# Three token chunks share each loaded weight tile: the chunk loop moved innermost in 33 dense units of a decoder layer

## The chip, the cores and the metric

One NeuronCore of a Trainium2 chip runs the whole program. TensorE does the matrix products (a weight load, shown as PEld, and a matmul, shown as PE, are separate records), VectorE (DVE), ScalarE (ACT) and GpSimd (POOL) do the rest, SyncE (SP) issues most transfers. The metric is the device time of one execution in microseconds; lower is better.

## The reference

One layer of a hybrid decoder for a prompt of 1024 tokens and 8 new tokens of other sequences, model width 1024:

```
h = rms_norm(x, norm1_g);  z = h @ w_in          # 1024 -> 3*1024 + 1024 + 2*256 + 2*1024
cb, cc, ch, q, k, v, ga, gb = split(z)
y_conv = (cb * short_conv(cc * ch)) @ w_conv_out
y_attn = sliding_window_attention(q, k, v) @ w_attn_out
x = x + (sigmoid(ga) * y_conv + sigmoid(gb) * y_attn) @ w_o
x = x + hierarchical_moe(rms_norm(x, norm2_g))    # 32 experts, two for each token
```

All data are float32.

## The kernel before, in words

The tokens (1024 + 8 = 1032 = T) lie along the free dimension and are cut into three chunks of 344 columns (CH). A dense product is cut into *units*: one unit makes 128 output channels for all 1032 tokens. Its inner dimension of 1024 is eight steps (KT = 8, index k). To keep float32 accuracy, each operand is held as a high part and a rest (`w_hi`, `w_lo`, `h_hi`, `h_lo`), and one step is three matmuls: high weights by high data, high weights by data's rest, weights' rest by high data. The weights stand still in the array (the stationary operand, 128x128), the tokens stream through (the moving operand, 344 columns). A unit is therefore 3 chunks x 8 steps x 3 products = 72 matmuls. In the kernel before, `unit_chunk` finishes one chunk (24 matmuls into one PSUM bank) before the next chunk begins; chunk c has bank c (`DN = bank[0:3]`).

The stages, in order of the program: stage A (10 units: q and k of two head groups, `units_a`; the five units of t = 0 have the relative-position bias rows interleaved, `bias_head`; the five of t = 1 are a loop of their own), V (the values, 9 token tiles), stage B (24 units of the convolution inputs, interleaved with attention), stage C (32 units, `unit_c`, numbered n = 0 to 31: the two gates, the attention projection from `o_hi`/`o_lo`, the convolution projection from `a_hi`/`a_lo`), D (the output projection, `step_d`, and the router), E (the 32 experts, gate, up and down products).

Around a unit, all order is by semaphores counted. SP loads a unit's weights into one of two or three slots once the unit that used the slot has ended (`chunk_done`); ACT copies the high part (`split_hi`), DVE subtracts it (`split_lo`, which gives `lo_ready`), PE waits for `lo_ready`. After each chunk PE counts `chunk_done`; ACT reads a gate chunk through a sigmoid (`gate_chunk`, counts `gate_out`), DVE reads a q, k or projection chunk (`units_a`, `projected`, `conv_projected`, counts `chunk_out`), and PE waits for one of these two before it writes the same bank again, one unit later. Units n = 0 to 3 of stage C also carry the attention of the 8 new tokens (`caches`); n = 4 starts as `o_lo_done` counts up, n = 18 as `a_lo_done` does.

Of the kernel before, what the change touches and what calls it, by code (L numbers as in the profile page):

```python
# [24 lines left out]
ALU = mybir.AluOpType  # L25
# [5 lines left out]
KT = D // P  # L31
# [75 lines left out]
def program(nc, x_prompt, x_sample, cache_conv, cache_k, cache_v, norm1_g, w_in, conv_w, w_conv_out,  # L107
# [11 lines left out]
    with ExitStack() as ctx:  # L119
# [182 lines left out]

        bank = [ctx.enter_context(nc.psum_tensor(f"bank{i}", [P, 512], F32)) for i in range(8)]
        DN, SCB, PTB, OB = bank[0:3], bank[3:5], bank[5], bank[6:8]
        KCB = [bank[3], bank[4], bank[5], bank[7]]
        gates2 = [[gate[:, CH * c:CH * c + CH] for c in range(3)], [gate_b[c][:, :] for c in range(3)]]
        ident = tab[:, C_ID:C_ID + P]
# [410 lines left out]
        def _(pe):  # L718
# [11 lines left out]
            def unit_chunk(slot, xh, xl, c, ready=None):  # L730
# [2 lines left out]
                split_product(DN[c][:, 0:CH], [((xh[:, k, cols], xl[:, k, cols]), (w_hi[:, slot, k, :], w_lo[:, slot, k, :]))  # L733
                                               for k in range(KT)], ready).then_inc(chunk_done, 1)

            pe.wait_ge(tab_loaded, 16)
            pe.wait_ge(cols_loaded, 48)
            pe.transpose(bank[7][:, 0:40], rows40[0:40, :], ident[0:40, 0:40]).then_inc(start_psum, 1)
# [156 lines left out]
            def caches(c):  # L895
# [44 lines left out]
                if c == 7:  # L940
# [18 lines left out]
            unit_c(2 * KT, 1, h_hi, h_lo, None, KT)  # L959
            unit_c(2 * KT + 1, 0, h_hi, h_lo, KT + 1, None)  # L960
            unit_c(2 * KT + 2, 1, a_hi, a_lo, KT + 2, None, ready=a_lo_done)
            unit_c(2 * KT + 3, 0, h_hi, h_lo, None, KT + 1)
            with pe.Fori(1, KT - 2) as j:
                unit_c(j * 2 + (2 * KT + 2), 1, a_hi, a_lo, j + (KT + 2), None)
                unit_c(j * 2 + (2 * KT + 3), 0, h_hi, h_lo, None, j + (KT + 1))
            unit_c(4 * KT - 2, 1, a_hi, a_lo, 2 * KT, None)
            unit_c(4 * KT - 1, 0, a_hi, a_lo, None, 2 * KT - 1)


            def rank(n, par, rows):  # L970
# [189 lines left out]
        def _(act):  # L1160
# [99 lines left out]
            store_o(1, KT - 1)  # L1260


            def gate_chunk(c, n, dst):

                act.wait_ge(chunk_done, n * 3 + (111 + c + 1))
                A.activation(dst, DN[c][:, 0:CH], ACT.Sigmoid).then_inc(gate_out, 1)

            def mix_of(j):
                return mix[:, bass.ds(j, 1), :].rearrange("p a t -> p (a t)")
# [36 lines left out]

            def conv_gate(n, par):
                for c in range(3):
                    gate_chunk(c, n, gates2[par][c])

            split_hi(0, 22)
            conv_gate(16, 0)
# [5 lines left out]

            a_split(0, 4)
            split_hi(1, 22)  # L1320
            gate_chunk(0, 17, gates2[1][0])
            a_split(4, 6)
            gate_chunk(1, 17, gates2[1][1])
            a_split(6, 8)
            gate_chunk(2, 17, gates2[1][2])
# [161 lines left out]
        def _(dve):  # L1487
# [48 lines left out]
            def units_a(t, first):  # L1536
                for i in range(5):
                    split_lo(t * 5 + (i + 1), (1, 2, 0, 1, 0)[i])
                    for c in range(3):
                        dve.wait_ge(chunk_done, t * 15 + (3 * i + c + 1))  # L1540
                        dst = q_sb[:, bass.ds(t * 4 + i, 1), CH * c:CH * c + CH] if i < 4 else k_sb[:, bass.ds(t, 1), CH * c:CH * c + CH]
                        V.tensor_copy(dst, DN[c][:, 0:CH].unsqueeze(1)).then_inc(chunk_out, 1)
                        if first and (i or c):
                            keep_bias(3 * i + c - 1)

# [206 lines left out]
            def projected(n, j):  # L1752

                for c in range(3):
                    cols = slice(CH * c, CH * c + CH)
                    dve.wait_ge(chunk_done, n * 3 + (111 + c + 1))
                    m = mix[:, bass.ds(j, 1), cols].rearrange("p a t -> p (a t)")
                    V.tensor_tensor(m, m, DN[c][:, 0:CH], ALU.mult).then_inc(chunk_out, 1)

            for n in range(AHEAD, 2 * AHEAD):  # L1760
                split_lo(U_C + n + 1, n % 2)
                projected(n, n - AHEAD)

            def conv_projected(n, j, par, after=None):

                for c in range(3):
                    g = gates2[par][c]
                    dve.wait_ge(chunk_done, n * 3 + (111 + c + 1))
                    m = mix[:, bass.ds(j, 1), CH * c:CH * c + CH].rearrange("p a t -> p (a t)")
                    step.after(V.tensor_tensor(g, g, DN[c][:, 0:CH], ALU.mult))  # L1770
                    V.tensor_tensor(m, m, g, ALU.add).then_inc(chunk_out, 1)
                    if after is not None:
                        after(c)

            with dve.Fori(AHEAD, KT) as jj:
                split_lo(jj * 2 + (U_C + 1), 0)
                split_lo(jj * 2 + (U_C + 2), 1)
                projected(jj * 2 + 1, jj)
            split_lo(U_C + 17, 0)
            for k in range(KT):  # L1780
                if k == 4:
# [308 lines left out]
```

## Time and profile before

| what | value |
| --- | --- |
| median of 3 runs | 1684.39 us (1683.79 to 1686.82) |
| span of the profiled execution | 1682.9 us |
| PE busy | 1613.2 us, 96% of the span, 9427 matmuls |
| PEld busy | 1470.9 us, 87%, 9427 weight loads |
| DVE, ACT, POOL busy | 1104.4, 845.3, 231.8 us |
| stage A, units of t = 1 | 100.7 to 157.4 us of the span |
| stage C, units n = 4 to 31 | 605.9 to 923.7 us of the span |

The profiled execution has only its span, from the first to the last instruction; the three runs are timed apart from it, and their median is 1.5 us longer. Matmul records overlap, so PE's busy time is no measure of how full the array is: the distance from one matmul's start to the next one's is.

### The profile page before, as it was taken

To read this page: it belongs to the slowest core of one execution; us is meant where nothing else is said; L and a number is where in the kernel's file an instruction comes from. 1 tells how busy PE (TensorE), PEld (TensorE's weight loads), DVE (VectorE), ACT (ScalarE), POOL (GpSimd) and SP (SyncE) were. 2 spreads that over 40 slices of the span, in tenths; PEclk is the share of its full clock that TensorE was granted. 3 is DMA by queue.
4 is the path that set the end of the run, shared out by engine and by line. 5 is a ranking of instruction groups with operands and counts; after the bars stand their busy time and mean duration, and the time that the engine had idled before them with its cause. 6 is when DMAs were issued, how large, how long until landed. Compare 5 with 4: busy or idle time off the path is not lost.

```text
span 1682.9 us, 26202 instructions
## 1 busy us (share of the span) xinstructions
PE 1613.2 (96%) x9427; PEld 1470.9 (87%) x9427; DVE 1104.4 (66%) x1967; ACT 845.3 (50%) x1234; POOL 231.8 (14%) x245
## 2 busy tenths in 40 slices
PE   5999999999999999999999999799999999999992
PEld 4999999999999999999999887688888888877781
DVE  5332588888887232114214676898998998888893
ACT  6011366666665321112112211678878778778783
POOL 1111011110110000000000111322122122232310
PEclk9999999999999999999999999799999999999996
DMA  5252111111112111131113712999999999999966
GB/s 151 72 137 79 55 51 51 50 49 39 50 50 88 30 39 50 50 137 52 50 50 126 291 71 82 357 393 379 370 377 376 380 375 379 369 373 370 361 222 224
DMA packets 131857, 305.30 MB, mean 181 GB/s; under 512 B 30404, under 2 KB 92080, under 8 KB 106936
## 3 DMA queue, kind: packets, MB, share of 16 engines
q1 hardware_dynamic: 115415, 267.76, 43.3%
q0 software_dynamic: 16384, 36.76, 7.5%
q8 instruction: 37, 0.61, 0.2%
q14 instruction: 21, 0.16, 0.0%
HBM read 282.81 MB, written 40.41 MB: 192 GB/s over the span
## 4 chain that ended last, share of the span: by engine, by line
PE 88%; DMA 6%; DVE 3%; issue 1%; ACT 1%; SPq 0%; DVEq 0%; POOLq 0%; ACTq 0%
PE bank L725 10%; PE bank L727 9%; PE bank L726 9%; PE bank L1071 8%; PE bank L1059 6%; PE bank L1061 6%; PE bank L1060 6%; PE bank L871 5%; PE bank L873 5%; PE bank L872 5%; DMA e_raw<-in_w_e_gate_dram 5%; PE bank L1019 2%; PE bank L1021 2%; PE bank L1023 2%; PE bank L832 2%; PE bank L1048 1%
## 5 line engine op out<-in xcount | busy, mean ns | idle before, releaser
L1967 DVE TENSOR_TENSOR e_lo<-e_raw,e_hi 128x2048 fp32r<-128x2048 f32 x192 | 433.4, 2288 | 55.4 <-ACT e_hi L1378 52.5
L1378 ACT ACTIVATE e_hi<-e_raw 128x2048 fp32r<-128x2048 f32 x192 | 364.5, 1920 | 50.0 <-DMA e_raw<-in_w_e_gate_dram 20.0
L1167 ACT ACTIVATE w_hi<-w_raw 128x1024 fp32r<-128x1024 f32 x68 | 71.6, 1054 | 325.5 <-DMA w_raw<-in_w_in_dram 182.2
L1493 DVE TENSOR_TENSOR w_lo<-w_raw,w_hi 128x1024 fp32r<-128x1024 f32 x68 | 83.2, 1223 | 203.4 <-ACT w_hi L1167 203.4
L1059 PE MATMUL bank<-e_hi,xT_hi 128*128 128x512 f32 x512 | 205.4, 401 | 3.4 <-DVE xT_lo L1978 3.4
L725 PE MATMUL bank<-h_hi,w_hi 128*128 128x344 f32 x624 | 202.5, 324 | 1.1 <-DVE h_lo L1512 1.1
L1061 PE MATMUL bank<-e_hi,xT_lo 128*128 128x512 f32 x512 | 201.5, 394 | 0.0
L1060 PE MATMUL bank<-e_lo,xT_hi 128*128 128x512 f32 x512 | 201.3, 393 | 0.0
L726 PE MATMUL bank<-h_lo,w_hi 128*128 128x344 f32 x624 | 199.6, 320 | 0.0
L727 PE MATMUL bank<-h_hi,w_lo 128*128 128x344 f32 x624 | 199.6, 320 | 0.0
L871 PE MATMUL bank<-h_hi,w_hi 128*128 128x344 f32 x576 | 190.2, 330 | 0.0
L873 PE MATMUL bank<-h_hi,w_lo 128*128 128x344 f32 x576 | 184.2, 320 | 0.0
L872 PE MATMUL bank<-h_lo,w_hi 128*128 128x344 f32 x576 | 184.1, 320 | 0.0
L725 PEld LDWEIGHTS bank<-h_hi,w_hi 128*128 128x128 f32 x624 | 117.8, 189 | 5.0 <-issue 3.5
L1059 PEld LDWEIGHTS bank<-e_hi,xT_hi 128*128 128x128 f32 x512 | 96.2, 188 | 26.6 <-issue 6.2
L727 PEld LDWEIGHTS bank<-h_hi,w_lo 128*128 128x128 f32 x624 | 117.8, 189 | 0.0
L726 PEld LDWEIGHTS bank<-h_lo,w_hi 128*128 128x128 f32 x624 | 117.6, 188 | 0.0
L1061 PEld LDWEIGHTS bank<-e_hi,xT_lo 128*128 128x128 f32 x512 | 96.1, 188 | 22.9
L1060 PEld LDWEIGHTS bank<-e_lo,xT_hi 128*128 128x128 f32 x512 | 96.2, 188 | 20.6
L872 PEld LDWEIGHTS bank<-h_lo,w_hi 128*128 128x128 f32 x576 | 108.7, 189 | 0.0
L871 PEld LDWEIGHTS bank<-h_hi,w_hi 128*128 128x128 f32 x576 | 108.5, 188 | 0.0
L873 PEld LDWEIGHTS bank<-h_hi,w_lo 128*128 128x128 f32 x576 | 108.2, 188 | 0.0
(351 smaller groups left out, 3164.3 us busy)
## 6 DMA issues: line engine op xcount, KB each, us to landing
e_raw<-in_w_e_gate_dram SPq DMA_DIRECT2D x64, 1024.0 KB, 19.9
e_raw<-in_w_e_up_dram SPq DMA_DIRECT2D x64, 1024.0 KB, 21.1
e_raw<-in_w_e_down_dram SPq DMA_DIRECT2D x64, 1024.0 KB, 21.6
w_raw<-in_w_in_dram SPq DMA_DIRECT2D x104, 256.0 KB, 3.3
a_spill<-y_sb POOLq DMA_DIRECT2D x8, 516.0 KB, 4.0
a_raw<-a_spill SPq DMA_DIRECT2D x2, 2064.0 KB, 12.9
x_tok<-in_x_prompt_dram SPq DMA_DIRECT2D x4, 1024.0 KB, 10.7
w_raw<-in_w_attn_out_dram SPq DMA_DIRECT2D x32, 128.0 KB, 3.0
```

The costliest lines, as they stand in the source:

```text
L725: pe.matmul(out, wh, xh, start=i == 0, stop=False)
L726: pe.matmul(out, wh, xl, start=False, stop=False)
L727: mm = pe.matmul(out, wl, xh, start=False, stop=i == len(pairs) - 1)
L871: pe.matmul(DN[c][:, 0:CH], w_hi[:, (s + 1) % 3, k, :], h_hi[:, k, cols], start=k == 0, stop=False)
L872: pe.matmul(DN[c][:, 0:CH], w_hi[:, (s + 1) % 3, k, :], h_lo[:, k, cols], start=False, stop=False)
L873: mm = pe.matmul(DN[c][:, 0:CH], w_lo[:, (s + 1) % 3, k, :], h_hi[:, k, cols], start=False, stop=k == KT - 1)
L1059: pe.matmul(out, xT_hi[:, par, kk, :], wh, start=kk == 0, stop=False)
L1060: pe.matmul(out, xT_hi[:, par, kk, :], wl, start=False, stop=False)
L1061: mm = pe.matmul(out, xT_lo[:, par, kk, :], wh, start=False, stop=kk == KT - 1)
L1071: mm = pe.matmul(bank[first_bank + x][:, :], a[:, kk, :], w[:, 1024 * k + 512 * x:1024 * k + 512 * x + 512], start=st, stop=kk == 3 and a ...
L1378: A.activation(e_hi[:, slot % 4, :], e_raw[slot][:, :], ACT.Copy).then_inc(e_hi_done, 1)
L1967: V.tensor_tensor(e_lo[slot][:, :], e_raw[slot][:, :], e_hi[:, slot % 4, :].bitcast(F32), ALU.subtract).then_inc(e_lo_done, 1)
```

## The change

In 32 units (the five of stage A's t = 1, and n = 4 to 30 of stage C) a new function, `unit_wide`, makes the chunk the innermost loop: for each step k and each of the three products, the same stationary tile is named for chunks 0, 1 and 2 in turn, into three banks. The three chunks of a unit so end together, at its last three matmuls. Units alternate between two sets of banks, 0 to 2 and 3 to 5 (`SETS`). The 33rd unit (n = 31) keeps the old order in the second set. PE's waits ahead of a unit are rewritten: it waits once, for all that was in the set two units before. The readers on ACT and DVE take the bank from `SETS`; their order is the same as before, and so is that of SP. The two waits at the entries of V and D are renumbered for the new banks.

```diff
+        SETS = [bank[0:3], bank[3:6]]
...
+            def unit_wide(banks, slot, xh, xl, ready=None):
+
+                for k in range(KT):
+                    if ready is not None:
+                        pe.wait_ge(ready, k + 1)
+                    for w, x, first, last in ((w_hi, xh, k == 0, False), (w_hi, xl, False, False), (w_lo, xh, False, k == KT - 1)):
+                        for c in range(3):
+                            mm = pe.matmul(banks[c][:, 0:CH], w[:, slot, k, :], x[:, k, CH * c:CH * c + CH], start=first, stop=last)
+                            if last:
+                                mm.then_inc(chunk_done, 1)
...
+                    if not first:
+                        if i == 0:
+                            pe.wait_ge(bias_row_done, HEADS)
+                        pe.wait_ge(chunk_out, u * 3 - 3)
+                        unit_wide(SETS[(i + 1) % 2], (0, 1, 2, 0, 1)[i], h_hi, h_lo)
+                        continue
...
-                pe.wait_ge(chunk_out, 30 + n - 2)
+                pe.wait_ge(chunk_out, 30 + n - 2 if n > 2 else 27)
...
+            def unit_w(n, half, slot, xh, xl, freed, ready=None):
+
+                pe.wait_ge(lo_ready, n + (U_C + 1))
+                for signal, count in freed:
+                    pe.wait_ge(signal, count)
+                unit_wide(SETS[half], slot, xh, xl, ready)
+
...
-                unit_c(n, 1 - n % 2, o_hi, o_lo, AHEAD if n == AHEAD else None, n - AHEAD, ready=o_lo_done if n == AHEAD else None)
+                unit_w(n, n % 2, 1 - n % 2, o_hi, o_lo, [(gate_out, 12)] if n < 6 else [(chunk_out, 3 * n + 96)],
+                       ready=o_lo_done if n == AHEAD else None)
             with pe.Fori(AHEAD, KT) as j:
-                unit_c(j * 2, 1, h_hi, h_lo, None, j)
-                unit_c(j * 2 + 1, 0, o_hi, o_lo, j + 1, None)
+                unit_w(j * 2, 0, 1, h_hi, h_lo, [(gate_out, j * 3), (chunk_out, j * 3 + 108)])
+                unit_w(j * 2 + 1, 1, 0, o_hi, o_lo, [(chunk_out, j * 3 + 111)])
...
-                    pe.wait_ge(chunk_out, 158 + n)
+                    pe.wait_ge(chunk_out, 156 + n)
```

PE at the start of unit n = 4 of stage C. The tile behind `bank` is the moving data, the one after it the stationary weights. Before:

```order
L725 MATMUL bank0<-o_hi_53,w_hi_88 128x344 [waits o_lo_done,gate_out,lo_ready]
L726 MATMUL bank0<-o_lo_52,w_hi_88 128x344
L727 MATMUL bank0<-o_hi_53,w_lo_89 128x344
L725 MATMUL bank0<-o_hi_53,w_hi_88 128x344 [waits o_lo_done]
L726 MATMUL bank0<-o_lo_52,w_hi_88 128x344
L727 MATMUL bank0<-o_hi_53,w_lo_89 128x344
```

After, the same unit:

```order
L744 MATMUL bank0<-o_hi_53,w_hi_88 128x344 [waits o_lo_done,gate_out,lo_ready]
L744 MATMUL bank1<-o_hi_53,w_hi_88 128x344
L744 MATMUL bank2<-o_hi_53,w_hi_88 128x344
L744 MATMUL bank0<-o_lo_52,w_hi_88 128x344
L744 MATMUL bank1<-o_lo_52,w_hi_88 128x344
L744 MATMUL bank2<-o_lo_52,w_hi_88 128x344
L744 MATMUL bank0<-o_hi_53,w_lo_89 128x344
L744 MATMUL bank1<-o_hi_53,w_lo_89 128x344
L744 MATMUL bank2<-o_hi_53,w_lo_89 128x344
L744 MATMUL bank0<-o_hi_53,w_hi_88 128x344 [waits o_lo_done]
```

A step of k was three matmuls into one bank and is nine into three banks; six neighbours in a row now have the same stationary tile, where two had; the number of matmuls is the same.

PE from the last bias rows of stage A to the first unit of t = 1 (`relb_hi` and `relb_lo` are the bias product's operands). Before:

```order
L765 MATMUL bank6<-hot_r_122,relb_hi_105 128x384 [waits bias_row_done]
L765 MATMUL bank6<-hot_r_122,relb_lo_106 128x384
L789 MATMUL bank7<-hot_119,relc_118 128x129
L791 MATMUL bank7<-tab_93,hist_rows_120 128x16 x8
L793 UNCONDITIONAL_BRANCH
L725 MATMUL bank0<-h_hi_49,w_hi_88 128x344 [waits chunk_out,lo_ready]
```

After:

```order
L777 MATMUL bank6<-hot_r_122,relb_hi_105 128x384 [waits bias_row_done]
L777 MATMUL bank6<-hot_r_122,relb_lo_106 128x384
L807 MATMUL bank7<-hot_119,relc_118 128x129
L809 MATMUL bank7<-tab_93,hist_rows_120 128x16 x8
L811 UNCONDITIONAL_BRANCH
L744 MATMUL bank3<-h_hi_49,w_hi_88 128x344 [waits chunk_out,bias_row_done,lo_ready]
L744 MATMUL bank4<-h_hi_49,w_hi_88 128x344
```

The first unit of t = 1 now writes banks 3 to 5, which the bias rows used, and waits until DVE has copied the last of them.

## Rows read from the trace of the kernel before

**Rows 1.** The page, parts 1 and 2: PE and weight loads, granted clock.

```profile
PE 1613.2 (96%) x9427; PEld 1470.9 (87%) x9427; DVE 1104.4 (66%) x1967; ACT 845.3 (50%) x1234; POOL 231.8 (14%) x245
...
PEclk9999999999999999999999999799999999999996
```

**Rows 2.** The page, part 4: shares of the chain that ended last.

```profile
PE 88%; DMA 6%; DVE 3%; issue 1%; ACT 1%; SPq 0%; DVEq 0%; POOLq 0%; ACTq 0%
```

**Rows 3.** Timeline of PE (start us, us): chunk starts of unit 8, then unit 9.

```profile
652.07 0.32 PE L725 MATMUL bank<-h_hi,w_hi 128*128 128x344 f32 x1
...
655.84 0.33 PE L725 MATMUL bank<-h_hi,w_hi 128*128 128x344 f32 x1
...
659.62 0.32 PE L725 MATMUL bank<-h_hi,w_hi 128*128 128x344 f32 x1
...
663.39 0.32 PE L725 MATMUL bank<-o_hi,w_hi 128*128 128x344 f32 x1
```

**Rows 4.** The page, part 5: groups of one line (busy us, mean ns).

```profile
L725 PE MATMUL bank<-h_hi,w_hi 128*128 128x344 f32 x624 | 202.5, 324 | 1.1 <-DVE h_lo L1512 1.1
...
L726 PE MATMUL bank<-h_lo,w_hi 128*128 128x344 f32 x624 | 199.6, 320 | 0.0
L727 PE MATMUL bank<-h_hi,w_lo 128*128 128x344 f32 x624 | 199.6, 320 | 0.0
...
L726 PEld LDWEIGHTS bank<-h_lo,w_hi 128*128 128x128 f32 x624 | 117.6, 188 | 0.0
```

**Rows 5.** Timeline of PE in D: eight matmuls from first to last row.

```profile
934.96 0.62 PE L1019 MATMUL bank<-wo_hi,mix_hi 128*128 128x512 f32 x2
...
936.78 0.62 PE L1021 MATMUL bank<-wo_lo,mix_hi 128*128 128x512 f32 x2
```

**Rows 6.** Timeline of PE in E, gate product: twelve matmuls into one bank.

```profile
1300.19 0.39 PE L1059 MATMUL bank<-e_hi,xT_hi 128*128 128x512 f32 x1
...
1302.97 0.39 PE L1059 MATMUL bank<-e_hi,xT_hi 128*128 128x512 f32 x1
```

**Rows 7.** Timeline of PE in unit 3, at half the granted clock: seven matmuls.

```profile
589.86 0.49 PE L726 MATMUL bank<-h_lo,w_hi 128*128 128x344 f32 x1
...
591.87 0.49 PE L727 MATMUL bank<-h_hi,w_lo 128*128 128x344 f32 x1
```

**Rows 8.** Timeline, all engines, at the start of t = 1.

```profile
99.30 1.49 DVE L1548 COPY bias_row<-bank 128x384 f32<-128x384 f32 x3
...
100.70 0.43 PE L725 MATMUL bank<-h_hi,w_hi 128*128 128x344 f32 x1
```

**Rows 9.** Timeline, all engines, from stage A to V.

```profile
157.62 0.52 DVE L1542 COPY k_sb<-bank 128x344 f32<-128x344 f32 x1 [3.26 <-PE bank L727]
158.05 1.22 DVE L1493 TENSOR_TENSOR w_lo<-w_raw,w_hi 128x1024 fp32r<-128x1024 f32 x1
...
159.32 0.38 PE L803 MATMUL bank<-w_hi,h_hi 128*128 128x256 f32 x1 [1.74 <-DVE w_lo L1493]
```

**Rows 10.** Timeline, all engines, at unit n = 4: its first and second chunk.

```profile
605.90 0.32 PE L725 MATMUL bank<-o_hi,w_hi 128*128 128x344 f32 x1
...
606.10 0.46 ACT L1266 ACTIVATE mix<-bank 128x344 f32<-128x344 f32 x1 [0.48 <-PE bank L727]
...
607.55 2.38 DVE L1750 TENSOR_TENSOR o_lo<-q_sb,o_hi 128x1032 fp32r<-128x1032 f32 x2 [0.44 <-ACT o_hi L1292]
...
610.57 0.32 PE L725 MATMUL bank<-o_hi,w_hi 128*128 128x344 f32 x1
```

**Rows 11.** Timeline of ACT and DVE in units 13 and 14.

```profile
712.79 1.06 ACT L1167 ACTIVATE w_hi<-w_raw 128x1024 fp32r<-128x1024 f32 x1 [3.37 <-DMA w_raw<-in_w_in_dram]
...
726.79 1.23 DVE L1493 TENSOR_TENSOR w_lo<-w_raw,w_hi 128x1024 fp32r<-128x1024 f32 x1 [5.98 <-ACT w_hi L1167]
```

**Rows 12.** Timeline, all engines, from unit n = 31 to D.

```profile
920.62 1.22 DVE L1803 TENSOR_TENSOR mix_lo<-mix,mix_hi 128x1024 fp32r<-128x1024 f32 x1 [0.95 <-ACT mix_hi L1344]
...
923.75 0.63 PE L1019 MATMUL bank<-wo_hi,mix_hi 128*128 128x512 f32 x2
```

More of the change, by code:

```diff
@@ L953, in _ @@
             for n in range(AHEAD, 2 * AHEAD):
-                unit_c(n, 1 - n % 2, o_hi, o_lo, AHEAD if n == AHEAD else None, n - AHEAD, ready=o_lo_done if n == AHEAD else None)
+                unit_w(n, n % 2, 1 - n % 2, o_hi, o_lo, [(gate_out, 12)] if n < 6 else [(chunk_out, 3 * n + 96)],
+                       ready=o_lo_done if n == AHEAD else None)
             with pe.Fori(AHEAD, KT) as j:
-                unit_c(j * 2, 1, h_hi, h_lo, None, j)
-                unit_c(j * 2 + 1, 0, o_hi, o_lo, j + 1, None)
[L959 to L962, printed above, removed]
-            with pe.Fori(1, KT - 2) as j:
[L964 to L967, printed above, removed]
+                unit_w(j * 2, 0, 1, h_hi, h_lo, [(gate_out, j * 3), (chunk_out, j * 3 + 108)])
+                unit_w(j * 2 + 1, 1, 0, o_hi, o_lo, [(chunk_out, j * 3 + 111)])
+            unit_w(2 * KT, 0, 1, h_hi, h_lo, [(gate_out, 24)])
+            unit_w(2 * KT + 1, 1, 0, h_hi, h_lo, [(chunk_out, 135)])
+            unit_w(2 * KT + 2, 0, 1, a_hi, a_lo, [(gate_out, 27)], ready=a_lo_done)
+            unit_w(2 * KT + 3, 1, 0, h_hi, h_lo, [(gate_out, 30)])
+            with pe.Fori(1, KT - 2) as j:
+                unit_w(j * 2 + (2 * KT + 2), 0, 1, a_hi, a_lo, [(chunk_out, j * 3 + 135)])
+                unit_w(j * 2 + (2 * KT + 3), 1, 0, h_hi, h_lo, [(gate_out, j * 3 + 30)])
+            unit_w(4 * KT - 2, 0, 1, a_hi, a_lo, [(chunk_out, 153)])
+            pe.wait_ge(lo_ready, U_C + 4 * KT)
+            pe.wait_ge(gate_out, 48)
+            for c in range(3):
+                cols = slice(CH * c, CH * c + CH)
+                split_product(SETS[1][c][:, 0:CH], [((a_hi[:, k, cols], a_lo[:, k, cols]), (w_hi[:, 0, k, :], w_lo[:, 0, k, :]))
+                                                    for k in range(KT)]).then_inc(chunk_done, 1)
             def rank(n, par, rows):
@@ L1260, in _, with gate_chunk @@
             store_o(1, KT - 1)
-            def gate_chunk(c, n, dst):
+            def gate_chunk(c, n, dst, half=0):
                 act.wait_ge(chunk_done, n * 3 + (111 + c + 1))
-                A.activation(dst, DN[c][:, 0:CH], ACT.Sigmoid).then_inc(gate_out, 1)
+                A.activation(dst, SETS[half][c][:, 0:CH], ACT.Sigmoid).then_inc(gate_out, 1)
             def mix_of(j):
@@ L1308, in conv_gate @@
                 for c in range(3):
-                    gate_chunk(c, n, gates2[par][c])
+                    gate_chunk(c, n, gates2[par][c], 0 if isinstance(n, int) and n == 16 else 1)
             split_hi(0, 22)
@@ L1320, in _ @@
             split_hi(1, 22)
-            gate_chunk(0, 17, gates2[1][0])
+            gate_chunk(0, 17, gates2[1][0], 1)
             a_split(4, 6)
-            gate_chunk(1, 17, gates2[1][1])
+            gate_chunk(1, 17, gates2[1][1], 1)
             a_split(6, 8)
-            gate_chunk(2, 17, gates2[1][2])
+            gate_chunk(2, 17, gates2[1][2], 1)
             with act.Fori(0, (KT - 2) // 2) as i:
@@ L1541, in units_a @@
                         dst = q_sb[:, bass.ds(t * 4 + i, 1), CH * c:CH * c + CH] if i < 4 else k_sb[:, bass.ds(t, 1), CH * c:CH * c + CH]
-                        V.tensor_copy(dst, DN[c][:, 0:CH].unsqueeze(1)).then_inc(chunk_out, 1)
+                        src = (DN if first else SETS[(i + 1) % 2])[c][:, 0:CH]
+                        V.tensor_copy(dst, src.unsqueeze(1)).then_inc(chunk_out, 1)
                         if first and (i or c):
@@ L1750, in _, with projected @@
                 V.tensor_tensor(o_lo[:, k, :], q_sb[:, k, :], o_hi[:, k, :].bitcast(F32), ALU.subtract).then_inc(o_lo_done, 1)
-            def projected(n, j):
+            def projected(n, j, half):
                 for c in range(3):
@@ L1757, in projected @@
                     m = mix[:, bass.ds(j, 1), cols].rearrange("p a t -> p (a t)")
-                    V.tensor_tensor(m, m, DN[c][:, 0:CH], ALU.mult).then_inc(chunk_out, 1)
+                    V.tensor_tensor(m, m, SETS[half][c][:, 0:CH], ALU.mult).then_inc(chunk_out, 1)
             for n in range(AHEAD, 2 * AHEAD):
                 split_lo(U_C + n + 1, n % 2)
-                projected(n, n - AHEAD)
+                projected(n, n - AHEAD, n % 2)
             def conv_projected(n, j, par, after=None):
@@ L1769, in conv_projected @@
                     m = mix[:, bass.ds(j, 1), CH * c:CH * c + CH].rearrange("p a t -> p (a t)")
-                    step.after(V.tensor_tensor(g, g, DN[c][:, 0:CH], ALU.mult))
+                    step.after(V.tensor_tensor(g, g, SETS[1 if isinstance(n, int) and n == 31 else 0][c][:, 0:CH], ALU.mult))
                     V.tensor_tensor(m, m, g, ALU.add).then_inc(chunk_out, 1)
@@ L1777, in _ @@
                 split_lo(jj * 2 + (U_C + 2), 1)
-                projected(jj * 2 + 1, jj)
+                projected(jj * 2 + 1, jj, 1)
             split_lo(U_C + 17, 0)
```

## Prediction

> **What bounds the kernel now.** I read the page's busy times first, then the chain that ended last, then the affected stage on PE's timeline. PE has something in flight 96% of the span, with one weight load for each matmul (9427 of both), at full granted clock in nearly every slice [rows 1]; the chain that ended last is PE for 88% [rows 2]. So a gain must shorten PE's own stream, and time saved on DVE or ACT is worth nothing here. How full that stream is shows in distances between starts. Unit 8 of stage C begins at 652.07 and unit 9 at 663.39: 11.32 us for 72 matmuls, 0.157 us each, without a pause [rows 3]. The 32 units that are rewritten are 32 x 72 = 2304 matmuls, some 362 us of the 1682.9.
>
> What is in 0.157 us? At the half clock (1.2 GHz) seven matmuls of 344 columns take 591.87 - 589.86 = 2.01 us, 0.287 each [rows 7]; 344 columns at 1.2 GHz are 0.287 us, so one column takes one clock. At 2.4 GHz, the full one, 344 columns are 0.143 us, and a matmul here has 14 ns left over. That remainder is all that a better order of the same matmuls can win: 2304 x 14 ns = 32 us, if it went entirely.
>
> **The change part by part.**
>
> *Reuse of the stationary tile.* Nothing is removed: as many matmuls, of the same shape, are named. Reuse pays only if a tile that is named again costs less. The kernel before has that case in every step: L725 and L726 have the same `w_hi` tile, L727 has another. The second use shows its own 188 ns load, 624 for 624, and matmul means are 320 ns for the repeat and 320 ns for the change of tile [rows 4] (L725's 324 hold the chunk starts and the stalls of the start). Stage D goes further: L1019 and L1021 have the same `mix_hi` tile four times in a row, in two banks alternately, and eight matmuls take 936.78 - 934.96 = 1.82 us, 0.2275 each [rows 5]; 512 columns at 2.4 GHz are 0.213, so 14 ns are left there too. Same remainder with a repeated tile and a new one, in one bank and in two: I take **0 us** for reuse. The gate product of E, one bank, reads 2.78 us for twelve, 0.232 each [rows 6], 4 ns more than D; it runs while the expert weights stream in and both other engines work, so I don't put this down to the bank, but it is the bound on the good side: 2304 x 4 ns = **-9 us**.
>
> Of this the Trainium skill, TensorE: Matmul & The Clock Gate, Part 2 (step 1), says that splitting the load from the matmul lets you load once and multiply repeatedly, and its section on the back-to-back issue gap gives N / 2.4 + 2.5 ns at full clock, 146 ns for 344 columns (estimate from that page); by it, with loads gone from 56 of a unit's 72 matmuls, the change would bring 1792 x 11 ns = 20 us. The trace of before shows a load for every matmul, so it doesn't bear that out for this kernel's data type.
>
> *Chunk starts.* Chunks of unit 8 take 3.77, 3.78 and 3.77 us [rows 3], against 24 x 0.157 = 3.77. A start of a chunk (waits, next bank, next columns) costs at most 10 ns. Two of three starts in a unit go: between 0 and 32 x 20 ns; I take half the 0.02 us by which the unit exceeds 72 x 0.157, with rounding: **-0.3 us**.
>
> *Three results at once.* They are read after the unit's end instead of during it. For a set to come free PE waits on the unit before last, so the readers have a whole unit, 11.3 us; a DVE read takes 0.52 [rows 9], an ACT read 0.46 [rows 10], three of either under 1.6 us; in the convolution part each chunk has two DVE operations, some 3.2 us. What stands behind them in those queues is the split of later weights. Those wait for transfers: ACT idles 3.37 us before its copy and DVE 5.98 us before the subtraction [rows 11], more than the two late reads that are newly ahead of them (1.0 us; without that cover PE would wait that long at each unit). Loads start at the ends of units, as before: SP's counts are all multiples of three there. **0 us.**
>
> *Entry of t = 1.* PE now waits until DVE has copied the last bias row. The three copies end at 99.30 + 1.49 = 100.79, PE started at 100.70 [rows 8]; with 0.05 us from DVE's end to PE's start (159.27 to 159.32, [rows 9]) it starts at 100.84: **+0.14 us**.
>
> *Entry of V.* V needs a weight split (158.05) which on DVE stands behind the last read of stage A (157.62) [rows 9]. Now three reads stand there, the first two matmuls earlier: 157.31 + 3 x 0.43 (the distance of read and split) = 158.60, so V starts later by **+0.55 us**.
>
> *Unit n = 4.* PE waits for the third gate of unit 3 instead of the first. That sigmoid ends at 606.10 + 0.46 = 606.56, so the unit starts at 606.61 and not at 605.90: **+0.71 us**. On the other hand its first chunk took 610.57 - 605.90 = 4.67 us instead of 3.77, since it caught up with `o_lo` [rows 10]. Now a step lasts nine matmuls (1.41 us): step 6 comes 54 matmuls after the start, at 615.1, and the last `o_lo` ends at 609.93 [rows 10]. That stall goes: **-0.90 us**. Unit 18 meets `a_lo` with yet more room.
>
> *Exit to D.* The reads of units 30 and 31 run over wo's splits on DVE; by the queue's order `mix_lo` for D's first tile shifts from 921.84 by less than 0.3 us, and D's first matmul is at 923.75 [rows 12]. **0 us**, with 1.9 us of cover; D's later tiles have more.
>
> Sum: -0.3 + 0.14 + 0.55 + 0.71 - 0.90 = +0.2 us on a span of 1682.9. The median of the runs is 1684.39, 1.5 us above that span, so I forecast **1684.5 us**, no change. What a measurement here can tell is about 0.2%, 3.4 us, or 1.5 ns on each of the 2304 matmuls.
>
> **Rivals.**
>
> *Matmuls get cheaper.* Either alternation of banks or the reload of the tile that already stands there trims the 14 ns. For it: E's one-bank row is 4 ns above D's two-bank row, -9 us, 1675 us; at the far end loads of a standing tile cost nothing, 1792 x 14 ns = -25 us, 1659 us. Against it: [rows 4], and that unit 8 with one bank already stands at D's remainder. 0.14, nearly all of it at the near end. That the change doesn't do what it says, no load saved, is my forecast itself.
>
> *Matmuls get dearer.* Every matmul goes to another bank and other columns than the one before. For it: the second chunk's 3.78 us against 3.77, up to 10 ns for one such step; c0 to c1 and c1 to c2 would then be paid at two of three matmuls: 1536 x 10 ns = +15 us, 1700 us. Against it: D changes bank and columns at every matmul and has the same 14 ns. It decides from 1.5 ns each. 0.08.
>
> *Results in a heap.* If a unit's reads do hold up a weight split, every unit starts late; 0.11 us at each of 32 units is enough, 1.0 us (two late reads with no cover) would give +32 us, 1716 us. Against it: the 3.37 and 5.98 us of idle time [rows 11]. 0.03.
>
> *The clock.* If the order made PE pause between groups so that the granted clock fell to 1.2 GHz, a matmul would take 0.287 us [rows 7]: 2304 x 0.130 = +300 us, 1984 us. D alternates banks with the full clock kept [rows 1, 5]. 0.01. The same page, section on a second failure mode by PSUM-queue cycling, warns of this for cycling through banks; no stretch of this trace shows it.
>
> **Numbers.** No change has 0.74: 1684.5, by its own terms 1682 to 1687. The range reaches down to the bank gain and a little past the run spread above: 1676 to 1690. Faster by over 0.2%: 0.14; slower: 0.12; within: 0.74.
>
> **What would show it.** In the changed profile: as many loads as matmuls; starts 0.157 us apart inside a wide unit and 11.3 us from unit to unit; V's first matmul 2.3 us after the last of stage A (1.74 idle before); about 0.7 us before unit n = 4 and no stall inside; no PE idle time at later units. I am wrong if starts come closer than 0.155 us (a repeated tile or another bank is cheaper after all), if they are over 0.159 apart, or if PE waits at the seams of units for `w_lo`.

## The result and the profile after

| | median us | runs | ratio to the kernel before |
| --- | --- | --- | --- |
| before | 1684.52 (1683.23 to 1686.82) | 8 | |
| changed | 1689.26 (1685.97 to 1691.47) | 8 | 1.0023, 95% interval 1.0013 to 1.0033 |

The changed kernel is slower by 0.23%. The interval lies wholly above 1 and has the bound of 0.2% inside it, so it is a small loss, on the line that I had drawn for "no change": the point is just beyond it, on the side to which I gave 0.12, and the interval can't decide between the two. The time is 4.8 us above the number and above the 1682 to 1687 that I gave for no change by its own terms; it is inside the range by the margin at its upper end. The profiled execution of the changed kernel is the shortest of its eight (1685.97 us, span 1684.4, clock 0.986; the spans of the others are 1685.5 to 1689.9), so its span says less than its distances.

The page of the changed kernel, parts 1, 2 and 4 (busy us, share, instructions; granted clock in 40 slices; shares of the chain that ended last):

```profile
PE 1612.2 (96%) x9427; PEld 1470.0 (87%) x9427; DVE 1101.8 (65%) x1967; ACT 843.9 (50%) x1234; POOL 229.9 (14%) x245
...
PEclk9999999999999999999999999899999999999996
...
PE 84%; DMA 9%; DVE 3%; issue 1%; ACT 1%; POOL 0%; SPq 0%; DVEq 0%; POOLq 0%; ACTq 0%
```

As many loads as matmuls, as before [rows 1]: no load was saved, so the chunks name the same weight tile but share no load of it. (The title counts 33 units; 32 have the new order, as the 33rd, n = 31, keeps the old one.) Part 5 of the page, the new line's three products (busy us, mean ns, idle time):

```profile
L744 PE MATMUL bank<-h_hi,w_hi 128*128 128x344 f32 x408 | 86.6, 321 | 0.1
L744 PE MATMUL bank<-h_lo,w_hi 128*128 128x344 f32 x408 | 86.5, 320 | 0.0
L744 PE MATMUL bank<-h_hi,w_lo 128*128 128x344 f32 x408 | 86.2, 320 | 0.0
```

PE does not wait at the seams of units (0.1 us in 17 units; [rows 4] had means of 320 and 324). But the distance of starts grew. PE's timeline, the start of unit 5, of unit 8 (three groups of three matmuls and the next one) and of unit 30:

```profile
617.97 0.32 PE L744 MATMUL bank<-o_hi,w_hi 128*128 128x344 f32 x1
...
652.07 0.64 PE L744 MATMUL bank<-h_hi,w_hi 128*128 128x344 f32 x3
652.54 0.66 PE L744 MATMUL bank<-h_lo,w_hi 128*128 128x344 f32 x3
653.03 0.63 PE L744 MATMUL bank<-h_hi,w_lo 128*128 128x344 f32 x3
653.50 0.32 PE L744 MATMUL bank<-h_hi,w_hi 128*128 128x344 f32 x1
...
902.13 0.32 PE L744 MATMUL bank<-a_hi,w_hi 128*128 128x344 f32 x1
```

From 617.97 to 902.13 are 25 units: 284.16 / 25 = 11.366 us each, where [rows 3] have 11.32. That is 0.65 ns more for a matmul, and 0.047 us for a unit. It is not spread evenly: of a unit's first nine matmuls the second group of three takes 0.49 us, the first and the third 0.47, in every wide unit of stage C from unit 5 on, and the eight steps of such a unit take between 1.41 and 1.44 us, the first the longest.

The seams. First the start of t = 1, the last small matmuls of the bias part and the first of the unit; the first row is the kernel before's, whose unit starts at 100.70 [rows 8]:

```profile
100.11 0.66 PE L791 MATMUL bank<-tab,hist_rows 16*128 16x16 f32 x8
...
100.47 0.66 PE L809 MATMUL bank<-tab,hist_rows 16*128 16x16 f32 x8
...
101.25 0.72 PE L744 MATMUL bank<-h_hi,w_hi 128*128 128x344 f32 x3
```

The changed kernel, all engines from stage A to V, and at unit n = 4:

```profile
157.69 0.63 PE L744 MATMUL bank<-h_hi,w_lo 128*128 128x344 f32 x3
158.05 1.36 DVE L1574 COPY k_sb<-bank 128x344 f32<-128x344 f32 x3 [4.86 <-PE bank L744]
...
159.32 1.21 DVE L1524 TENSOR_TENSOR w_lo<-w_raw,w_hi 128x1024 fp32r<-128x1024 f32 x1
...
160.59 0.38 PE L821 MATMUL bank<-w_hi,h_hi 128*128 128x256 f32 x1 [2.27 <-DVE w_lo L1524]
...
605.62 0.32 PE L728 MATMUL bank<-h_hi,w_lo 128*128 128x344 f32 x1
605.97 0.46 ACT L1297 ACTIVATE mix<-bank 128x344 f32<-128x344 f32 x1 [0.49 <-PE bank L728]
606.53 0.72 PE L744 MATMUL bank<-o_hi,w_hi 128*128 128x344 f32 x3 [0.59 <-issue]
```

Three reads now stand before `w_lo`, and PE idles 2.27 us before V instead of 1.74 [rows 9]: +0.53. Unit 4 starts 0.56 us after ACT's last gate read begins, where it had started 0.20 us ahead of it [rows 10]: +0.76. Then it takes 617.97 - 606.53 = 11.44 us; before, it took 4.67 + 2 x 3.77 = 12.21 [rows 3, 10]: -0.77. At the start of t = 1 it is 0.32 us from the start of the last of the eight small matmuls of the bias part to the first of the unit, and 0.14 in the kernel before: +0.18.

The structure thus accounts for 30 x 0.047 (unit 4 is counted apart, and the first unit of t = 1 took 11.44 us in both kernels) + 0.18 + 0.53 + 0.76 - 0.77 = **+2.1 us**. Over the timed runs of the two kernels for which the span is recorded (90 before, 19 changed) the mean span is 1684.05 and 1687.63 us, +3.6. The rest I put down to the clock, which has two levels here: span x 2 x (1 - mean granted clock) is the time at 1.2 GHz, 54.1 us before and 57.6 after on average, 3.5 us more (standard error 1.1 us, from the scatter of the runs). About half of that is lost: **+1.7 us** (0.6). 2.1 + 1.7 = 3.8, against 3.6 measured. The first term is read from distances that repeat; the second is an estimate from means and carries their error.

### The profile page after: what moved, and what is told of

Read it like the earlier page. It is cut to its first block, busy times and chain, and to the rows that moved or that the text cites. A ratio compares the mean times of both kernels' runs of the same rounds, so it can differ in the third digit from the quotient of the medians.

```text
span 1684.4 us, 26179 instructions
## 1 busy us (share of the span) xinstructions
PE 1612.2 (96%) x9427; PEld 1470.0 (87%) x9427; DVE 1101.8 (65%) x1967; ACT 843.9 (50%) x1234; POOL 229.9 (14%) x245
## 4 chain that ended last, share of the span: by engine, by line
PE 84%; DMA 9%; DVE 3%; issue 1%; ACT 1%; POOL 0%; SPq 0%; DVEq 0%; POOLq 0%; ACTq 0%
PE bank L744 21%; PE bank L1102 8%; PE bank L1090 6%; PE bank L1092 5%; PE bank L1091 5%; PE bank L889 5%; PE bank L891 5%; PE bank L890 5%; DMA e_raw<-in_w_e_gate_dram 5%; PE bank L726 2%; PE bank L728 2%; PE bank L727 2%; PE bank L1050 2%; PE bank L1052 2%; PE bank L1054 2%; PE bank L850 2%
## 5 line engine op out<-in xcount | busy, mean ns | idle before, releaser
L1999 DVE TENSOR_TENSOR e_lo<-e_raw,e_hi 128x2048 fp32r<-128x2048 f32 x192 | 433.1, 2287 | 55.7 <-ACT e_hi L1409 52.9
L889 PE MATMUL bank<-h_hi,w_hi 128*128 128x344 f32 x576 | 190.2, 330 | 0.0
L891 PE MATMUL bank<-h_hi,w_lo 128*128 128x344 f32 x576 | 184.2, 320 | 0.0
L890 PE MATMUL bank<-h_lo,w_hi 128*128 128x344 f32 x576 | 184.1, 320 | 0.0
L890 PEld LDWEIGHTS bank<-h_lo,w_hi 128*128 128x128 f32 x576 | 108.7, 189 | 0.0
L889 PEld LDWEIGHTS bank<-h_hi,w_hi 128*128 128x128 f32 x576 | 108.5, 188 | 0.0
L891 PEld LDWEIGHTS bank<-h_hi,w_lo 128*128 128x128 f32 x576 | 108.2, 188 | 0.0
L1246 ACT ACTIVATE probs<-probs,negm 128x256 f32<-128x256 f32 (+1 forms) x128 | 62.4, 488 | 83.2 <-DVE sinkd L1676 83.1
L744 PE MATMUL bank<-h_hi,w_hi 128*128 128x344 f32 x408 | 86.6, 321 | 0.1
L744 PE MATMUL bank<-h_lo,w_hi 128*128 128x344 f32 x408 | 86.5, 320 | 0.0
L744 PE MATMUL bank<-h_hi,w_lo 128*128 128x344 f32 x408 | 86.2, 320 | 0.0
L1102 PE MATMUL bank<-e_hi,aT_hi 128*128 128x512 f32 x248 | 79.6, 402 | 0.0
L652 POOL DMA_INDIRECT summed_rows<-y_out,gidx x31 | 55.0, 1775 | 175.5 <-ACT y_out L1439 155.5
```

The costliest lines, as they stand in the source:

```text
L744: mm = pe.matmul(banks[c][:, 0:CH], w[:, slot, k, :], x[:, k, CH * c:CH * c + CH], start=first, stop=last)
L889: pe.matmul(DN[c][:, 0:CH], w_hi[:, (s + 1) % 3, k, :], h_hi[:, k, cols], start=k == 0, stop=False)
L890: pe.matmul(DN[c][:, 0:CH], w_hi[:, (s + 1) % 3, k, :], h_lo[:, k, cols], start=False, stop=False)
L891: mm = pe.matmul(DN[c][:, 0:CH], w_lo[:, (s + 1) % 3, k, :], h_hi[:, k, cols], start=False, stop=k == KT - 1)
L1102: mm = pe.matmul(bank[first_bank + x][:, :], a[:, kk, :], w[:, 1024 * k + 512 * x:1024 * k + 512 * x + 512], start=st, stop=kk == 3 and a ...
L1999: V.tensor_tensor(e_lo[slot][:, :], e_raw[slot][:, :], e_hi[:, slot % 4, :].bitcast(F32), ALU.subtract).then_inc(e_lo_done, 1)
```

## The experiments

My theory after the result: the loss is the longer distance of matmuls in the new order, and the entry of V. The rival: the sets and waits, that is, the new waits and the late reads hold PE up and the order is free. Medians, with as many runs as stand behind them:

| kernel | median us | runs | ratio, 95% interval | one unit, us |
| --- | --- | --- | --- | --- |
| before again | 1685.68 | 11 | 0.9999 (0.9991 to 1.0008) | 11.320 |
| changed again | 1689.42 | 11 | 1.0023 (1.0014 to 1.0031) | 11.366 |
| old order in the new sets | 1686.28 | 11 | 1.0000 (0.9991 to 1.0009) | 11.320 |
| chunk loop in the middle | 1684.81 | 12 | 0.9991 (0.9982 to 1.0000) | 11.280 |
| changed, V's split first | 1685.36 | 11 | 0.9999 (0.9990 to 1.0007) | 11.366 |
| before, V's split first | 1682.80 | 12 | 0.9983 (0.9975 to 0.9992) | 11.320 |
| middle loop, V's split first | 1682.00 | 12 | 0.9978 (0.9969 to 0.9986) | 11.280 |
| the same, both other seams undone | 1682.10 | 10 | 0.9977 (0.9968 to 0.9987) | 11.280 |
| tiles mixed | 1684.62 | 1 | | 11.366 |
| no repeat, in the kernel before | 1683.36 | 1 | | 11.320 |
| columns reversed | 1687.65 | 1 | | 11.300 |
| one set | 1746.64 | 1 | | mostly 12.5 to 14.8 |

The unit is the distance of starts from one whole unit to the next in stage C's profile. For the kernels with one run only the distances in the trace count; their times lie within the spread of single runs, but for the last.

**Both kernels again.**

> The kernel before, unchanged, as a measure of how far one program differs from itself. Theory 1 (the changed kernel is slower by its own instructions: a pitch of 157.9 ns instead of 157.2 in the wide units, +1.5 us, and later starts at the entries of t = 1, V and unit 4, about +0.9 us net; the rest is the length of the half-clock stretches, which differs from execution to execution): ratio 1.000 within 0.1%, and the spans of the runs fall as the mean granted clock rises, some 5 us for 0.006. Rival (the measured 0.23% is nothing but which executions had long half-clock stretches): runs of this kernel spread as wide as 1684 to 1691 us and reach the changed kernel's median.

> The changed kernel, unchanged. Theory 1: ratio 1.0015 to 1.003; in the trace units of 11.37 us again, V 2.4 us after stage A; at equal mean clock its span is 2 to 3 us above that of the kernel before. Rival (only the half-clock stretches): ratio falls to within 0.1% of 1, and at equal clock the spans are equal.

The difference came back in a second set of runs, 1.0023 with an interval that again excludes 1.

**Which part: order, or sets and waits.** The first kernel keeps the sets, the waits and the readers of the change, and puts the chunk outermost again; the second puts it in the middle:

```diff
-                for k in range(KT):
-                    if ready is not None:
-                        pe.wait_ge(ready, k + 1)
-                    for w, x, first, last in (...):
-                        for c in range(3):
+                for c in range(3):
+                    for k in range(KT):
+                        if ready is not None and c == 0:
+                            pe.wait_ge(ready, k + 1)
+                        for w, x, first, last in (...):
```

> The changed kernel with its bank sets and its waits, but each unit again chunk by chunk (the chunk loop outermost, the stationary tile named for one chunk at a time). Theory 1: units of 11.32 us, the V entry back at 1.7 us of idle PE, the wait of about 0.7 us ahead of unit 4 stays and the 0.9 us stall inside its first chunk returns; so +0.9 us on the kernel before, ratio 1.0005. Theory 2 (the new waits and sets are what costs, not the loop order): ratio stays at 1.002. Theory 3 (a tile that stands already is cheaper to load, hidden in the changed kernel by something else): slower than the changed kernel.

```diff
-                    for w, x, first, last in (...):
-                        for c in range(3):
+                    for c in range(3):
+                        for w, x, first, last in (...):
```

> The changed kernel with the chunk loop in the middle: for each step k and each chunk the three products, so that the bank changes after three matmuls and not after each, and the stationary tile is repeated only once in three as in the kernel before. If the change of bank and columns at every matmul makes the 0.65 ns of pitch: units fall to 11.32 to 11.34 us, 1.0 to 1.5 us less than the changed kernel; the V entry stays at 2.3 us. If the place of the three ends (all at the unit's end, reads together) makes it: units stay at 11.37 us. If repeats of a tile saved anything: units longer than 11.37 us.

Old order in the new sets: units of 11.320 us, idle time before V as in the kernel before, no loss. V's first matmul and the starts of units 4, 5 and 30 in this run:

```profile
162.53 0.39 PE L821 MATMUL bank<-w_hi,h_hi 128*128 128x256 f32 x1 [1.74 <-DVE w_lo L1524]
...
608.45 0.40 PE L744 MATMUL bank<-o_hi,w_hi 128*128 128x344 f32 x1 [0.59 <-issue]
...
619.90 0.32 PE L744 MATMUL bank<-o_hi,w_hi 128*128 128x344 f32 x1
...
902.90 0.32 PE L744 MATMUL bank<-a_hi,w_hi 128*128 128x344 f32 x1
```

283.00 / 25 = 11.320 us. So two sets with waits on the unit before last cost nothing that can be measured except at the seams; the rival falls. One expectation failed: unit 4 takes 11.45 us here and not 12.2. Its stall does not return in the old order, since the unit starts as late as in the changed kernel and `o_lo` has had that much longer to get ready. The loop in the middle, with eight times as many changes of bank as the kernel before, has the *shortest* units, shorter than the 11.32 to 11.34 us that I expected (V's first matmul, then the starts of units 5 and 30):

```profile
160.81 0.39 PE L821 MATMUL bank<-w_hi,h_hi 128*128 128x256 f32 x1 [1.74 <-DVE w_lo L1524]
...
621.00 0.32 PE L744 MATMUL bank<-o_hi,w_hi 128*128 128x344 f32 x1
...
903.00 0.32 PE L744 MATMUL bank<-a_hi,w_hi 128*128 128x344 f32 x1
```

282.00 / 25 = 11.280 us, 156.7 ns for a matmul, 0.040 us below the old order. That V would still idle as in the changed kernel was wrong: its chunks end 0.47 us apart, so two reads are done when the third result comes, and the idle time before V, 1.74 us, is that of the kernel before [rows 9]. The first unit of t = 1 ran partly at half clock in both of these profiles (below).

**What in the order.** Three kernels. In the first each of the changed kernel's three neighbours takes another product, so that seven of a step's nine matmuls have another stationary tile than the one before them, where the changed kernel has two, with banks and columns as in the changed kernel. In the second, the kernel before, the middle and last product are exchanged, so that the one repeat of a step goes. In the third the columns go down while the banks still go up, except in each unit's last three matmuls:

```diff
+                            w, x = ((w_hi, xh), (w_hi, xl), (w_lo, xh))[(s + c) % 3]
```

> The changed kernel with the nine matmuls of a step in another order: the bank still changes at every matmul, but the three products go round with the chunks, so that the stationary tile is another one than at the matmul before in five or six of nine and not in two of nine. If a repeated tile saves anything, units grow over 11.37 us, by up to 32 x 14 ns = 0.45 us; if repeats are worth nothing, they stay at 11.3 to 11.4 us.

```diff
-                    pe.matmul(out, wh, xl, start=False, stop=False)
-                    mm = pe.matmul(out, wl, xh, start=False, stop=i == len(pairs) - 1)
+                    pe.matmul(out, wl, xh, start=False, stop=False)
+                    mm = pe.matmul(out, wh, xl, start=False, stop=i == len(pairs) - 1)
```

> The kernel before with the second and third product of a step exchanged, in every unit of its chunk-by-chunk form: high weights, rest of the weights, high weights. The stationary tile is now another one at every matmul, where one in three was a repeat. If a repeat saves anything, units grow over 11.32 us (by 24 x 14 ns = 0.34 us if it saved the whole remainder); if nothing, 11.32 us.

```diff
-        SETS = [bank[0:3], bank[3:6]]
+        SETS = [[bank[2], bank[1], bank[0]], [bank[5], bank[4], bank[3]]]
...
-                        for c in range(3):
+                        for c in (0, 1, 2) if last else (2, 1, 0):
```

> As the changed kernel, but within each step and product the three chunks are taken in the order 2, 1, 0 (the last group of a unit in the order 0, 1, 2, so that the counting stays), and the bank of a chunk is mirrored: chunk 0 has bank 2 (or 5), chunk 2 bank 0 (or 3). So the banks are written in ascending order as in the changed kernel, while the moving columns go downwards. Theory A, the change of bank sets the distance of matmuls: unit length 11.367 us, the same distances position by position as the changed kernel (162, 172 and 168 ns at the third to fifth). Theory B, the place of the moving columns sets it: the distances change, and a unit is shorter or longer than 11.367 by 0.02 us or more. Span of the profiled execution 1684 to 1690 us either way.

PE's timeline, starts of units 5 and 30. Tiles mixed:

```profile
617.72 0.32 PE L746 MATMUL bank<-o_hi,w_hi 128*128 128x344 f32 x1
...
901.88 0.32 PE L746 MATMUL bank<-a_hi,w_hi 128*128 128x344 f32 x1
```

No repeat, in the kernel before:

```profile
618.01 0.32 PE L725 MATMUL bank<-o_hi,w_hi 128*128 128x344 f32 x1
...
901.01 0.32 PE L725 MATMUL bank<-a_hi,w_hi 128*128 128x344 f32 x1
```

Columns reversed (the second start of a group is that of unit 8, as in the changed kernel's rows above):

```profile
618.78 0.32 PE L744 MATMUL bank<-o_hi,w_hi 128*128 128x344 f32 x1
...
652.68 0.62 PE L744 MATMUL bank<-h_hi,w_hi 128*128 128x344 f32 x3
653.14 0.64 PE L744 MATMUL bank<-h_lo,w_hi 128*128 128x344 f32 x3
653.62 0.64 PE L744 MATMUL bank<-h_hi,w_lo 128*128 128x344 f32 x3
654.09 0.32 PE L744 MATMUL bank<-h_hi,w_hi 128*128 128x344 f32 x1
...
901.28 0.32 PE L744 MATMUL bank<-a_hi,w_hi 128*128 128x344 f32 x1
```

Mixed: 284.16 us for 25 units, to the last digit that of the changed kernel; inside the units, too, each of the 72 starts is at the same distance from the unit's first as there, to 1 ns. No repeat: 283.00, that of [rows 3] (25 x 11.32). A repeated stationary tile is thus worth nothing in either order, and its loss costs nothing. Reversed: 282.50, 11.300 each, with other distances inside the first nine (0.46, 0.48, 0.47 where the changed kernel has 0.47, 0.49, 0.47). So the distance does not hang on the sequence of banks alone; the sequence of moving columns, or how both go together, is in it. It is not the number of changes either: 3 changes of chunk in a unit give 11.320, 24 give 11.280, 72 give 11.366 or 11.300. What the rule is stays open; no run changes the order of the banks and keeps that of the columns.

**The entry of V.** In three kernels DVE's split for V is moved ahead of the last three reads of stage A; PE's count for it is the same:

```diff
+                    if not first and i == 4:
+                        split_lo(U_V + 1, 2)
...
-            split_lo(U_V + 1, 2)
```

> The changed kernel, with V's second weight split moved on DVE ahead of the reads of stage A's last unit, so that V needn't wait for them. By structure V's 2.43 us of idle PE go, so 2.4 us less than the changed kernel. Theory 1a (the longer pause at V's entry also brings on the extra half-clock stretches of the changed kernel, whose runs have 57.5 us at half clock on the mean against 54.4 before): half-clock time returns to 54.5 or less and the ratio to the kernel before falls to 0.9995 to 1.000. Theory 1b (the extra half-clock time arises elsewhere or is chance): ratio 1.0008, half-clock time stays at 57.

> The kernel before with the same move of V's second weight split. Its pause of 1.9 us at V's entry goes: ratio 0.9989 if nothing else moves; 0.998 if the half-clock stretch that some executions have there goes as well.

> The version with the chunk loop in the middle and V's second weight split moved: units of 11.28 us instead of 11.32 (-1.3 us), no pause at V (-1.9 us), unit 4's stalls as in the changed kernel: 3.1 us less than the kernel before, ratio 0.998; with the V half-clock stretch gone 0.997. If it isn't faster than the kernel before, the sum of these terms isn't what sets the time.

The changed kernel with this move, DVE and PE around V:

```profile
155.84 1.23 DVE L1524 TENSOR_TENSOR w_lo<-w_raw,w_hi 128x1024 fp32r<-128x1024 f32 x1 [1.45 <-ACT w_hi L1198]
...
159.03 0.63 PE L744 MATMUL bank<-h_hi,w_lo 128*128 128x344 f32 x3
...
159.38 0.94 DVE L1576 COPY k_sb<-bank 128x344 f32<-128x344 f32 x2 [2.32 <-PE bank L744]
159.49 0.28 PE L821 MATMUL bank<-w_hi,h_hi 128*128 128x256 f32 x1
```

The idle time is gone. By the distance of starts, from the last matmul of stage A to V's first, the move takes 2.43 us out of the changed kernel (2.59 to 0.16) and 1.90 out of the kernel before (2.06 to 0.16); these are more than the 2.27 and 1.74 us of idle time, since matmul records overlap. The medians fell by 4.1 us (1689.42 to 1685.36, each beside runs of the kernel before that agree to 0.3 us) and by 2.9 (1685.68 to 1682.80). The surplus of 1.7 and 1.0 us is no larger than the uncertainty of these differences (2.0 and 1.4 us), so it is likely and not shown. The time at half clock fell with it, from 57.6 to 55.7 us (1.3 us is one standard error here) and from 54.1 to 52.4 (0.6); half of that is 0.9 and 0.8. My two theories for the changed kernel differ in this: the ratio is what 1a said, but 55.7 us lies between 1a's 54.5 and 1b's 57. With the loop in the middle and this move, 1682.00 us: the order and the seam together, and faster than both kernels of the change. Against the kernel before with the move alone (1682.80) the intervals overlap.

**The second set, and the last two seams.** One set: both sets are banks 0 to 2 and PE waits for the readers of the unit just before, so that the heap of results has no cover. Seams: in the best kernel t = 1 starts in banks 0 to 2 and no longer waits for the bias rows in its first unit, and unit 4 waits for the gates chunk by chunk.

```diff
-        SETS = [bank[0:3], bank[3:6]]
+        SETS = [bank[0:3], bank[0:3]]
...
-                        pe.wait_ge(chunk_out, u * 3 - 3)
+                        pe.wait_ge(chunk_out, u * 3)
```

> The changed kernel with one set of three banks instead of two, and PE's waits put on the reads of the unit just before. It shows what the second set hides: after each unit PE waits for three reads. By the reads' durations (0.46 to 0.52 us each, two operations each in the convolution part, 0.3 us until the first starts) 1.6 to 3.5 us for each of 31 units, 60 to 80 us in all, 1750 us; more if PE's pauses bring the clock down.

```diff
+                        if k == 0 and freed is not None:
+                            freed(c)
...
-                        unit_wide(SETS[(i + 1) % 2], (0, 1, 2, 0, 1)[i], h_hi, h_lo)
+                        unit_wide(SETS[i % 2], (0, 1, 2, 0, 1)[i], h_hi, h_lo,
+                                  freed=lambda c, u=u, i=i: pe.wait_ge(chunk_out, u * 3 + (c - 2)) if i == 0 else None)
```

> The chunk loop in the middle, V's weight split moved, and the two other late starts taken away: the units of t = 1 begin in banks 0 to 2, so that the first one needn't wait for the last bias row, and unit 4 waits for unit 3's gates chunk by chunk. Against the kernel before by terms: pitch -1.3 us, V -1.9, the half-clock stretch that some executions have at V about -1.0, unit 4's own stall -0.9, nothing at t = 1: -5.1 us, ratio 0.997. If the seams are not what they seem it stays at 0.998.

One set, the group of the new line and the start of two units on PE's timeline:

```profile
L744 PE MATMUL bank<-h_hi,w_hi 128*128 128x344 f32 x408 | 88.1, 324 | 31.1 <-DVE mix L1803 18.9 <-DVE mix L1790 6.2 <-DVE q_sb L1574 4.9
```

```profile
676.19 0.74 PE L744 MATMUL bank<-o_hi,w_hi 128*128 128x344 f32 x3 [1.02 <-ACT mix L1297]
...
687.62 1.36 DVE L1790 TENSOR_TENSOR mix<-mix,bank 128x344 f32 x3 [6.13 <-PE bank L744]
...
689.03 0.74 PE L744 MATMUL bank<-h_hi,w_hi 128*128 128x344 f32 x3 [1.24 <-DVE mix L1790]
```

Now every unit waits for three reads, 1.02 us for ACT's and 1.24 for DVE's (units 9 and 10), and some 3 us where a chunk has two operations on DVE (units of 12.5 and 14.8 us by turns from unit 20 on; the 18.9 us behind L1803 are those waits). The time of this one run is 61 us above the median of the kernel before. The second set is what makes the late reads free.

With the seams undone, V's first matmul, unit 4 and the start of t = 1 show no added wait in the trace (unit 4 starts 0.16 us after the matmul before it, t = 1 0.14 after), and in the two profiles the stretches from the bias part to unit 5 are 1.0 us shorter together (0.15 to V's entry, 0.79 from there to unit 4, 0.08 in unit 4). The mean spans differ by 0.2 us only, 1680.3 and 1680.1, and the ratios by 0.0001; the gain that was expected is not shown. These runs had 54.1 us at half clock against 52.6, which would take about 0.7 us of it, but that difference is within its scatter.

**The clock.** The granted clock around the entries of t = 1 and V (windows: us, busy time and instructions of each engine, granted clock, DMA share, GB/s). The changed kernel:

```profile
101.00:106.00 5.00, 4.88 (x33) 4.82 (x32) 1.87 (x4) 1.06 (x1) 1.12 (x3) 1.00 1.13 296
157.00:165.00 8.00, 5.73 (x46) 5.45 (x45) 2.92 (x5) 2.29 (x5) 5.21 (x10) 1.00 0.23 68
...
618.00:900.00 282.00, 282.00 (x1788) 282.00 (x1787) 68.02 (x93) 46.76 (x66) 0.00 (x0) 1.00 0.20 62
```

The same kernel in its second profile, and the changed kernel with V's split first:

```profile
157.00:165.00 8.00, 5.73 (x33) 5.45 (x32) 2.50 (x5) 2.29 (x5) 5.49 (x10) 0.79 0.23 68
```

```profile
101.00:106.00 5.00, 4.94 (x22) 4.97 (x23) 1.69 (x3) 1.06 (x1) 0.93 (x2) 0.66 1.14 303
```

The same program has V's entry at full clock in one execution and partly at half in another: 0.79 over 8 us is 3.4 us at 1.2 GHz. It costs the stage 1.5 us: from V's first matmul to stage B's first are 25.94 us in the first profile and 27.49 in the second. The kernel before, profiled again, has such a stretch there as well (0.79 over the same window, and 27.49 us where its first profile has 25.97). At t = 1's entry the stretch is also 3.4 us long and makes the first unit 1.5 us longer (12.97 instead of 11.44). It shows in four of the nine profiles whose first unit waits for the bias rows and in none of the five where it doesn't, which so few profiles can give by chance. Other stretches differ between profiles, too, whatever the order: from 585 to 606 us, ahead of unit 4, the granted clock is 0.76 to 0.92, and from 1050 to 1075 us 0.66 or 0.73 (one set, which is later there, left out). Inside the wide units the clock is full: 1.00 from 618 to 900.

## Why the prediction was right, and where it was wrong

- *Bound and reuse.* Right. PE's stream sets the time, loads stayed 9427, and reuse is worth 0: mixed and no repeat have the distances of the kernels that they were made from. What the Trainium skill, TensorE: Matmul & The Clock Gate, Part 2 (step 1), says on loading once and multiplying repeatedly is not borne out in this kernel: six neighbours with one tile, and a load for each.
- *Chunk starts.* This is the step that failed: "I take half the 0.02 us by which the unit exceeds 72 x 0.157", -0.3 us. I read the remainder of the unit as a cost of starts, of which half would go, and took D's 14 ns as a sign that a change of bank and columns at each matmul is free. But the 0.02 us is the rounding of 11.32 / 72 = 0.1572 to 0.157 and no cost of anything. Measured: 30 x 0.047 = +1.4 us. The rival "matmuls get dearer" was thus right in sign, with 0.65 ns for each matmul, below the 1.5 ns from which it decides by itself; its mechanism, a price for each change of bank and columns, is not, since a unit with 24 changes takes less time than one with 3.
- *Three results at once.* 0, right, and by the mechanism given: no idle time at the units, and one set, without the cover, cost 61 us.
- *Entries.* t = 1 +0.18 (predicted +0.14), V +0.53 (+0.55), unit 4 +0.76 and -0.77 (+0.71 and -0.90): right in size. For unit 4's second term the reason was not needed: with the same late start the old order loses its stall as well (11.45 us), and the longer step shows its worth only where the unit starts early (11.28 us, and no wait, with the seams undone). *Exit to D*: from unit 18's start to D's first matmul 159.09 us, 13 x 11.366 + 11.32: nothing added, right.
- *The clock.* The rival looked in the wrong place. Cycling through banks did not lower the clock (1.00 over 282 us). The Trainium skill, TensorE: Matmul & The Clock Gate, section on a second failure mode (PSUM-queue cycling), tells of a kernel where such cycling came with short pauses of PE between groups; in this case's wide units neither the pauses (0.1 us in 17 units) nor the loss of clock appear. But the sum priced V's pause by its length alone. The runs have 3.5 us more at half clock, some 1.7 us, and taking V's pause away gave perhaps 0.9 of it back. Where the other half arises is not settled: t = 1's entry is suspected from four of nine profiles against none of five, but undoing that wait brought no gain that could be measured.

Sum: +0.2 predicted, +2.1 by the structure and, as an estimate, +1.7 by the clock. (1684.39 + 0.2 is 1684.6, not the 1684.5 of the forecast; nothing hangs on it.) The forecast of no change was right in its main reason, that no load is saved and so nothing can be won by reuse, and short by two small terms of the same sign; that the time still fell inside the range is due to the range's margin.

## What to carry to other kernels

Before counting on a reused stationary tile, compare loads and matmuls in the trace: where each matmul has a load of its own, the loop order saves none. Moving a loop inward moves all results to the end of a unit; a second set of banks hides this between equal units (61 us here), but not at the seam to another stage, where DVE's queue should have the next stage's operand first: that one move brought 0.17% to the kernel before, more than any order of the matmuls tried here. And a pause of PE can cost more than its length when a stretch at half clock follows it, 1.5 us more in the profiles that have one at V's entry.

## What the runs showed of the hardware that was not expected

The distance of matmuls of one shape goes with the order of columns and banks, and repeats in every unit: 156.7, 156.9, 157.2 or 157.9 ns on average for 344 columns in four orders of the same 72 matmuls. From unit 5 to unit 29 each matmul's start, counted from its unit's first, repeats to 3 ns, in both profiles of the changed kernel alike. The product and the stationary tile have no part in it (mixed, no repeat), nor has the set of banks (old order in the new sets, 11.320 us). A pause of 1.7 to 2.3 us at V's entry was followed in one execution by 3.4 us at 1.2 GHz and in another of the same program by none. The entry of t = 1 that comes 0.18 us later was followed by such a stretch in the profiles of four kernels and not in those of the other four that have it.
